# The residual stream, the output products, the embedding and the norms of a macaron decoder layer turned from tokens on partitions to channels on partitions

### What is the reference?

```python
def layer(x, p_emb, ...):
    h = x + 0.5 * rmsnorm(swiglu(rmsnorm(x, ffn1_pre_g), ffn1_w_gate, ffn1_w_up, ffn1_w_down), ffn1_post_g)
    n = rmsnorm(h, mix_pre_g)
    proj = n @ w_in                                  # b_a | c_a | h_a | u | v, 512 columns each
    y_a = b_a * causal_dwconv(c_a * h_a)             # group A, short gated convolution
    v_n = rmsnorm(v per head)                        # group B, mixing inside chunks of 128 tokens
    y_b = u * (tril(w_s) @ v_n + b_s)
    y = concat(rmsnorm(y_a), rmsnorm(y_b)) @ w_out
    h = h + rmsnorm(y, mix_post_g)
    h = h + 0.5 * rmsnorm(swiglu(rmsnorm(h, ffn2_pre_g), ffn2_w_gate, ffn2_w_up, ffn2_w_down), ffn2_post_g)
    h = h + rmsnorm(sigmoid(h @ ple_w_gate) * (p_emb @ ple_w_proj), ple_post_g)
    return h, new_conv, v_cur
```

### Which lines change?

`h` is held with channels on partitions, in blocks of 128 channels. The down, output, gate and embedding products now keep a 128x128 block of weights stationary and move a tile of tokens; their tiles are 384, 384, 384 in the first pass, 512, 256, 256 in the second (embedding 512, 384, 128). The sum of squares over channels, now over partitions, is a product with a matrix of ones, eight matmuls for a tile, which leaves the sum on every partition; ScalarE makes the reciprocal root of the whole tile. Gains become a scalar per partition. The transposing DMAs, the loads of `x` by rows and of gains by broadcasts are gone; `y` is stored by channels and turned on the host. In the second pass the first FFN does two heads by the plain product and nine pairs by the seven-product scheme, where it did three and eight. The token sums of that scheme are made by quarters, earlier in gate/up.

The core of the diff (left out: the same turn in the loads and stores, the room for the intermediates, the places of the banks, the calls of the new functions in the mixer and gate/up):

```diff
@@ -73,6 +72,9 @@
         self.half = 64 * len(rows)
         self.nsub = 2 if self.half > 512 else 1
         self.sw = self.half // self.nsub
+        self.out_tiles = tiles if idx == 0 else [(0, 512), (512, 256), (768, 256)]
+        self.ple_tiles = tiles if idx == 0 else [(0, 512), (512, 384), (896, 128)]
+        self.no, self.np = len(self.out_tiles), len(self.ple_tiles)
...
@@ -88,12 +99,15 @@
 
     def heads(self, ffn):
 
-        return 2 if ffn else 3
+        return 2 if ffn else (3, 2)[self.idx]
...
-        def token_block(key, lhs, nk, f0, outs, first, final):
-
-            if final:
-                for k in range(nk):
-                    for hf, out in enumerate(outs):
-                        o = (k % 4) * 1024 + 512 * hf
-                        ins = pe.matmul(out, lhs(k), slot(f0 + k // 4)[:, o:o + 512], start=(k == 0), stop=(k == nk - 1))
...
-        def down(P, ffn):
-
-            p, st = P.idx, (D1, D2)[ffn]
...
+        def post_stat(P, st, ti, c):
+            p, w = P.idx, P.out_tiles[ti][1]
+            if c == 0:
+                bank(("post", p, st, ti), act_post.done("ln", p, st, ti))
+                summing.add(place["post", p, st, ti])
+            if c == 7:
+                summing.remove(place["post", p, st, ti])
+            pe.wait_ge(*act_post.done("sq", p, st, ti, c))
+            pe.matmul(bank_ap(place["post", p, st, ti])[:, 0:w], ones_t[:], sq_t[:, c % 2, 0:w], start=(c == 0),
+                      stop=(c == 7), skip_group_check=True).then_inc(*pe_norm.up("post", p, st, ti, c))
+
+        def pre_stat(P, st, ti, i):
+            p, w = P.idx, P.out_tiles[ti][1]
+            if i == 0:
+                bank(("pre", p, st, ti), act_pre.done("ln", p, st, ti))
+                summing.add(place["pre", p, st, ti])
+            if i == 3:
+                summing.remove(place["pre", p, st, ti])
+            pe.wait_ge(*act_pre.done("sq", p, st, ti, i))
+            for m in range(2):
+                ins = pe.matmul(bank_ap(place["pre", p, st, ti])[:, 0:w], ones_t[:], squares_at(P, st, ti, i)[:, m, 0:w],
+                                start=(i + m == 0), stop=(i + m == 4), skip_group_check=True)
+            ins.then_inc(*pe_norm.up("pre", p, st, ti, i))
+
+        def out_stage(P, st):
+
+
+            p = P.idx
+            ffn = {D1: 0, WO: None, D2: 1}[st]
+            nk = 8 if st == WO else NFF
+            f0 = 44 * p + {D1: F_DOWN[0], WO: F_OUT, D2: F_DOWN[1]}[st]
+            o = 3 if st == D1 else 4
+            for ti, (c0, w) in enumerate(P.out_tiles):
+                final = ti == P.no - 1
+                kh = 0 if st == WO else 16 if ti == 0 else 12 if final else 0
+                outs = {}
+
+                def multiply(c, k):
+                    lhs = slot(f0 + k // 4)[:, (k % 4) * 1024 + 128 * c:(k % 4) * 1024 + 128 * c + 128]
+                    rhs = nT_t[:, k, c0:c0 + w] if st == WO else hmid[:, k, c0:c0 + w]
+                    return pe.matmul(outs[c][:, 0:w], lhs, rhs, start=(k == 0), stop=(k == nk - 1), skip_group_check=True)
+
+                if st == WO:
+                    pe.wait_ge(*dve_norm.done(p, P.within(c0, w)[0]))
+                if st != WO and ti == 0:
                     pe.wait_ge(*dve_st.done(p, ffn, LAST_PAIR - 2, P.nsub - 1, "h12", 0))
-                if i == 4:
+                for i in range(kh // 4):
+                    if ti == 0:
+                        landed(f0 + i)
+                    for c in range(8):
+                        if i == 0:
+                            outs[c] = bank(("out", p, st, ti, c), act_post.done("z", p, st, ti, c))
+                        for k in range(4 * i, 4 * i + 4):
+                            ins = multiply(c, k)
+                    if final:
+                        ins.then_inc(*pe_tok.up("slot", f0 + i))
+                if st != WO and ti == 0:
+                    landed(f0 + 4)
+                    landed(f0 + 5)
                     pe.wait_ge(*dve_st.done(p, ffn, LAST_PAIR, P.nsub - 1, "h12", 0))
-                for b in range(3):
-                    if i == 0:
-                        outs[b] = pair(("tok", p, st, b), dve_post.done("scale", p, st, b))
-                    for hf, out in enumerate(outs[b]):
-                        for k in range(4 * i, min(4 * i + 4, NFF)):
-                            o = (k % 4) * 1024 + 512 * hf
-                            ins = pe.matmul(out, hmid[:, k, b * 128:(b + 1) * 128], slot(f0 + i)[:, o:o + 512],
-                                            start=(k == 0), stop=(k == NFF - 1), skip_group_check=True)
-                    if i == 5:
-                        ins.then_inc(*pe_tok.up(p, st, b))
-            for b in range(3, P.nb):
-                out = pair(("tok", p, st, b), dve_post.done("scale", p, st, b))
-                token_block((p, st, b), lambda k: hmid[:, k, b * 128:(b + 1) * 128], NFF, f0, out, False, b == P.nb - 1)
+                for c in range(8):
+                    if not kh:
+                        outs[c] = bank(("out", p, st, ti, c), act_post.done("z", p, st, ti, c))
+                    for k in range(kh, nk):
+                        if st == WO and ti == 0 and c == 0 and k % 4 == 0:
+                            landed(f0 + k // 4)
+                        ins = multiply(c, k)
+                    ins.then_inc(*pe_tok.up(p, st, ti, c))
+                    if c >= 1:
+                        post_stat(P, st, ti, c - 1)
+                    if st != D2 and ti >= 1 and o <= c < o + 4:
+                        pre_stat(P, st, ti - 1, c - o)
+                    if st == WO and ti == 0 and c == 2:
+                        statistic(P, P.nt - 1, 1)
+                post_stat(P, st, ti, 7)
 
...
+        def ple_stat(P, ti, c):
+            p, w = P.idx, P.ple_tiles[ti][1]
+            if c == 0:
+                bank(("ple", p, ti), act_ple.done("ln", p, ti))
+                summing.add(place["ple", p, ti])
+            if c == 7:
+                summing.remove(place["ple", p, ti])
+            pe.wait_ge(*act_ple.done("sq", p, ti, c))
+            pe.matmul(bank_ap(place["ple", p, ti])[:, 0:w], ones_t[:], sq_t[:, c % 2, 0:w], start=(c == 0),
+                      stop=(c == 7), skip_group_check=True).then_inc(*pe_norm.up("ple", p, ti, c))
+
+        def embedding(P):
+            p = P.idx
+            f0 = 44 * p
+            for ti, (c0, w) in enumerate(P.ple_tiles):
+                for to in P.outs_of(c0, w):
+                    pe.wait_ge(*dve_pre.done("cast", p, to))
+                for c in range(8):
+                    out = bank(("gate", p, ti, c), act_ple.done("sig", p, ti, c))
+                    for k in range(8):
+                        if ti == 0 and c == 0 and k % 4 == 0:
+                            landed(f0 + F_GATE + k // 4)
+                        a = (k % 4) * 1024 + 128 * c
+                        ins = pe.matmul(out[:, 0:w], slot(f0 + F_GATE + k // 4)[:, a:a + 128], nT_t[:, k, c0:c0 + w],
+                                        start=(k == 0), stop=(k == 7), skip_group_check=True)
+                    ins.then_inc(*pe_ple.up("gate", p, ti, c))
+                    out = bank(("emb", p, ti, c), dve_ple.done("prod", p, ti, c))
+                    if ti == 0 and c == 0:
+                        landed(f0 + F_EMB)
+                        pe.wait_ge(*pt_in.done(p, (1, 0)[p]))
+                    for k in range(2):
+                        a = k * 1024 + 128 * c
+                        ins = pe.matmul(out[:, 0:w], slot(f0 + F_EMB)[:, a:a + 128], pT_v[:, k, c0:c0 + w],
+                                        start=(k == 0), stop=(k == 1), skip_group_check=True)
+                    ins.then_inc(*pe_ple.up("emb", p, ti, c))
+                    if c >= 2:
+                        ple_stat(P, ti, c - 2)
+                ple_stat(P, ti, 6)
+                ple_stat(P, ti, 7)
+                if (p, ti) == (0, 1):
+                    x_stat(1, 0)
 
         pe.wait_ge(*pool_set.done("ones"))
         warm_up(110)
...
-        def post(P, st, b, c, j0):
-            p = P.idx
-            s = stat_post[p, st, b]
-            act.wait_ge(*pe_tok.done(p, st, b))
-            act.activation(out=junk_of(b, j0), in_=k8(pair_of("tok", p, st, b)[:]), func=AF.Square,
-                           accum_out=s[:, 0:1]).then_inc(*act_post.up("sum", p, st, b))
-            ladder(act_post, (p, st, b), s, c, D)
-
...
+        def post_block(P, st, ti, c):
+
+            p, w = P.idx, P.out_tiles[ti][1]
+            b = bank_of("out", p, st, ti, c)[:, 0:w]
+            act.wait_ge(*pe_tok.done(p, st, ti, c))
+            if c >= 2:
+                act.wait_ge(*pe_norm.done("post", p, st, ti, c - 2))
+            elif ti >= 1:
+                act.wait_ge(*pe_norm.done("post", p, st, ti - 1, c + 6))
+            elif p == 1 and st == D1:
+                act.wait_ge(*pe_norm.done("ple", 0, PASSES[0].np - 1, 7))
```

(209 more changed lines are left out.)

699 lines of the change are left out of this document (210 added, 489 removed).

### What did one profiled run look like?

The page is one execution under the profiler, slowest core; times in us unless marked ns, Lnnn a source line. Parts: engine busy times, 40 slices in busy tenths (PEclk is TensorE's granted clock), DMA queues, the critical chain, the costliest instruction groups (busy, mean ns, idle before and its releaser), DMA issues.

```text
span 1267.3 us, 21870 instructions; the slowest of 8 cores (1262.1 to 1267.3 us)
## 1 busy us (share of the span) xinstructions
PE 1227.1 (97%) x6873; PEld 665.3 (52%) x6952; DVE 769.6 (61%) x1186; ACT 556.1 (44%) x1215; POOL 94.2 (7%) x185
## 2 busy tenths in 40 slices
PE   8999999999999999999999999999999889999996
PEld 6567774455545677754444444444444334444443
DVE  3367761557688677734357667615567957771447
ACT  3335541444457355522168254414444724441237
POOL 2000010001000000010010000100010000001000
PEclk9999999999999999999999999999999999999999
DMA  9498449219824445468179975592496254548613
GB/s 210 95 219 185 71 72 146 50 26 178 137 46 79 89 76 88 73 104 143 31 155 266 230 114 82 86 149 48 86 166 117 53 98 68 95 76 138 116 25 133
DMA packets 88495, 140.08 MB, mean 111 GB/s; under 512 B 58304, under 2 KB 58560, under 8 KB 87872
## 3 DMA queue, kind: packets, MB, share of 16 engines
q0 software_dynamic: 25296, 90.25, 45.1%
q1 hardware_dynamic: 63088, 48.43, 14.7%
HBM read 206.03 MB, written 9.51 MB: 170 GB/s over the span
## 4 chain that ended last, share of the span: by engine, by line
PE 85%; DVE 6%; ACT 3%; issue 3%; DMA 2%; DVEq 0%; SPq 0%; ACTq 0%
PE ps L439 34%; PE ps L508 18%; PE ps L528 9%; PE ps L544 8%; PE ps L411 5%; PE ps L416 5%; PE ps L497 3%; PE ps L575 1%; DMA nT<-nbr 1%; PE ps L628 1%; DMA h<-xT 1%; DVE nT L1023 1%; DVE big L1026 1%; DVE nbr L1023 1%; DVE big L1023 1%
## 5 line engine op out<-in xcount | busy, mean ns | idle before, releaser
L439 PE MATMUL ps<-nT,ring 128*128 128x288 bf16 (+1 forms) x1622 | 269.5, 318 | 11.4 <-DVE big L1026 6.8
L439 PEld LDWEIGHTS ps<-nT,ring 128*128 128x128 bf16 x1632 | 159.2, 98 | 106.0 <-issue 17.3
L439 PE MATMUL ps<-ring 128*128 128x288 bf16 (+1 forms) x1215 | 205.6, 318 | 0.5
L508 PE MATMUL ps<-ring,big 128*128 128x512 bf16 x776 | 170.8, 379 | 0.8
L1463 POOL DMA_DIRECT2D ring<-w x170 | 89.9, 537 | 1074.4 <-PE ps L439 418.6
L1026 DVE TENSOR_TENSOR zsc<-ps,gains 128x1024 f32<-128x1024 f32 x51 | 62.2, 1220 | 171.3 <-ACT big L789 171.1
L439 PEld LDWEIGHTS ps<-ring 128*128 128x128 bf16 x1224 | 120.5, 98 | 69.1
L1026 DVE TENSOR_TENSOR zsc<-ps,zsc 128x288 f32<-128x288 f32 (+2 forms) x208 | 110.4, 545 | 50.6 <-PE ps L439 26.8
L789 ACT ACTIVATE big<-ps 128x1024 bf16<-128x1024 f32 x51 | 51.7, 1014 | 203.6 <-PE ps L528 104.5
L748 ACT ACTIVATE zsc<-ps 128x288 f32<-128x288 f32 (+1 forms) x204 | 95.7, 472 | 80.5 <-PE ps L439 61.7
L508 PEld LDWEIGHTS ps<-ring,big 128*128 128x128 bf16 x792 | 77.5, 98 | 93.4
(11 more groups left out here) (121 smaller groups left out, 1130.5 us busy)
## 6 DMA issues: line engine op xcount, KB each, us to landing
ring<-w POOLq DMA_DIRECT2D x170, 512.0 KB, 11.6
h<-x SPq DMA_DIRECT2D x17, 512.0 KB, 17.6
gains<-gain SPq DMA_DIRECT2D x12, 512.0 KB, 7.7
y<-big SPq DMA_DIRECT2D x12, 512.0 KB, 10.6
big<-xT SPq DMA_DIRECT2D x2, 2048.0 KB, 16.4
h<-xT SPq DMA_DIRECT2D x2, 1536.0 KB, 13.7
y<-zsc SPq DMA_DIRECT2D x4, 512.0 KB, 8.4
h<-xT SPq DMA_DIRECT2D x2, 768.0 KB, 6.7
```

The costliest lines, as they stand in the source:

```text
L439: ins = pe.matmul(out, weight[:, m, 128 * k:128 * k + 128], tokens[:, k0 + k, :], start=(start and k == 0), stop=(k == 3), skip_group_chec ...
L508: ins = pe.matmul(out, lhs(k), slot(f0 + k // 4)[:, o:o + 512], start=(k == 0), stop=(k == nk - 1))
```

### How long did it take before?

| what | before |
| --- | --- |
| time, median of 3 runs | 1268.07 us (1267.82 to 1269.18) |
| the profiled execution, its own time | 1268.59 us |
| its span, slowest core | 1267.3 us (the 8 cores: 1262.1 to 1267.3) |
| mean granted TensorE clock of that core | 0.994 |
| VectorE busy | 769.6 us (61%) |
| ScalarE busy | 556.1 us (44%) |
| weight loads of TensorE, overlapping its matmuls | 665.3 us (52%) |
| chain that ended last | PE 85%, DVE 6%, ACT 3%, issue 3%, DMA 2% |

### What happened to the run time?

Change in run time: +9.1%.

The changed kernel takes 1385.2 us, the median of the executions in which no die ran at a lower granted clock (two in which one did took 1516 and 1611 us), against 1268.62 us before on the same chip: a ratio of 1.0915, 95% interval 1.0894 to 1.0937, so 9.2% slower, or 116.6 us. The profiled execution's own time is 1385.27 us and its span 1383.9 us on the slowest core; the granted TensorE clock is 0.983 there (0.994 before).

A forecast was written before the change was run, and what follows sets the result against it. The prediction took TensorE to bound the kernel: 1268 + 44 (sums) - 2 (one head less) - 8 (removed waits) + 28 (new waits) = 1330 us. It predicted 1328 us, range 1302 to 1350.

The forecast's parts named there:

- The term for the sums: On TensorE, eight matmuls with ones per tile for each of six norms: 23.4 us first pass, 20.7 second, together 44 us.
- What is given back: On TensorE, time saved: 1.7 us for one plain head less in the second pass, 8 us for removed waits.
- one head less: In the second pass, one plain head less gives back 8 x 0.216 = 1.7 us.
- waits that end: Transposing DMAs held the plain gate product for 3.8 us; with other waits 8 us put back in all.
- The term for new waits: New TensorE stops at tile ends, behind D2, in the output product and at the second pass's start: 28 us, half guessed.
- the last sum of a tile: The last sum follows ScalarE's square at once: about 0.8 us with hand-overs at each of 18 tiles, 14 us.
- In the output product 4 us: In the output product, ScalarE and VectorE have little slack: some 4 us of new waits.
- In the embedding 6 us: Behind D2 VectorE adds a whole tile before the first embedding product, holding that stage's banks: about 6 us over both passes.
- the start of the second pass: At the start of the second pass, new waits add some 4 us.

### Why was the prediction wrong?

The prediction said 1328 us, 1302 to 1350; the kernel took 1385.2 us. The direction held, the size did not.

**The main cause.** With the residual's channels on partitions, a norm's sum is a matmul with ones, and so stands in TensorE's own program order: product, ScalarE's square, sum, ScalarE's root, VectorE's passes, the return of accumulator banks and of the rooms (buffers) for ScalarE's copies, next product. A run in which seven of eight of these matmuls moved only 64 columns, TensorE waited for no square, VectorE for no root, and no sum's bank for the root's logarithm, took 1291.7 us instead of 1385.2: 93.5 of the 116.6 us were gone. About 31 us of these are columns of sums (a sum of 384 columns takes 0.16 us in the chain, one of 64 columns 0.03); the other some 62 us are hand-overs, with the stretches of lower clock behind them. Taken away alone, the columns were worth 21.5 us, the wait for squares 34 us, the wait for the root 27 us.

**The term for the sums was right.** Prediction: eight matmuls for each of six norms and every tile, 44 us at 0.163 us for 384 columns and 0.216 us for 512. The trace has them at 0.16 us for 384, and TensorE, 97% busy before, had few gaps to hide them in: narrowing them alone to 64 columns, about 31 us of columns less, made the kernel 21.5 us faster.

**What is given back was nearly right.** Prediction: 2 us for one head less and 8 us for waits that end. Gate/up, both passes and both FFNs, went from 608.7 to 596.9 us with 2.2 us of new sums in it, so it gives 14 us back. The transposing DMAs had held TensorE for only 3.8 us; its waits for VectorE in the seven-product scheme, 9.3 us before, are gone as well.

**The term for new waits failed: 28 us forecast, 86 us measured** (all stage differences but gate/up's, without the sums). It priced the stops one by one, as if each tile's sum cost one square of ScalarE at its end and the rest ran beside the next tile.

- For the last sum of a tile 14 us were forecast, 0.8 us at each of the 18 tiles of down and output products. That price held: TensorE stood 0.6 to 0.7 us before it in each of the 12 tiles of the down products. But these alone took 26 us beyond their sums. Their idle time grew by 15 us; beside the last sums it holds waits of 1.5 and 1.6 us for a sum's bank and of 1.9 us for weights. The other 11 us count as busy and were not taken apart.
- In the output product 4 us were forecast; it got 19 us. TensorE stood 9.0 us there for squares of the products and 5.2 us for banks that a sum held until the root's logarithm had read it. A tile of 256 tokens holds 8 x 8 matmuls of 0.109 us, 7 us; with columns and squares taken away, the logarithm of such a tile still came 14.6 us after that of the tile ahead, because it stands behind copies that wait for VectorE to give back their rooms, and TensorE stood 6.58 us for that bank. With root and bank taken away too, and the rooms as they were, the stage took 68.1 us, before the change 66.3.
- In the embedding 6 us were forecast, for VectorE's work on the last tile behind D2; it got 40 us. That stop itself was near the forecast, 6.6 us in the first pass and 2.1 in the second. Missed altogether were the last two sums of each tile (waits of 0.5 to 0.8 us each) and the first of the next (1.4 to 3.3 us); in all TensorE stood 25.8 us before this stage's sums. In the last tile, 128 tokens wide, four blocks took 0.87 us for eight matmuls, twice the 0.44 of its first blocks, at a granted clock of 0.50. With VectorE's wait for the root taken away alone the stage took 113.7 us instead of 133.3, 5.6 us of that behind the last matmul.
- For the start of the second pass 4 us were forecast. Its first gate/up took 142.9 us against 141.9, though one plain head less gives 1.7 us back: some 3 us, near the forecast.
- The granted clock was left out. The trace has the embedding's matmuls of the two passes at a granted clock of 0.95 (over 64.6 us) and 0.91 (over 57.3 us), where it was 1.00 before; by these figures that is, as an estimate, at most some 8 us. Behind the 6.6 us stop eight matmuls took 2.56 us instead of 1.30 us, the lower of the two levels (granted 0.50 from 680.9 to 687.7 us). The Trainium skill, "TensorE: Matmul & The Clock Gate" (HAM oscillation — how this bites in real kernels), says that pauses of TensorE bring its clock down, so that the work behind them starts cold; the trace agrees, with these two numbers.

**How far the waits hide each other.** Without the wait for squares 42 us of waits vanished from TensorE's list, and the time fell by 34 us: some 20 us more of waits for banks took their place. That is why the single effects do not show the whole: only in the run that took away columns, squares, root and bank together was the output product back near its old length. The Trainium skill, "Perfetto Trace Analysis" (Optimization Strategy), reads a gap that repeats on the engine that should be full as a possible sign of too few buffers for the next tile; the trace agrees as far as the bank goes: with columns, squares and root taken away TensorE still waited 26 us for the sums' banks, and with these free at once the time fell by 25 us.

**What stays open.** 23 us over the kernel before remain with all four taken away, about 13 us of them columns of sums that were kept. The embedding there is still 20 us longer than before; its last, narrow tile (a wait of 4.1 us in its trace) and the sum for the next pass's norm (waits of 4.3 us) were not tried alone. Nor was a kernel with the norms right and two sets of rooms; whether it would be as fast as before is not shown.

### What carries over to other kernels?

Ask on which engine a reduction lands before turning a layout: here a sum along a row, which ScalarE made beside its square, became matmuls on the engine that was already 97% busy, 44 us that can be counted from the rows beforehand. Then follow one tile's norm around all engines until its rooms and banks are free, and set that length beside the time in which the bounding engine makes the next tile; where it is as long, look in the list of waits for the bank or room that the engine stands for. Here it was the bank of the sum: with columns, squares and root taken away, freeing it at once was worth 25 us. Whether a second set of rooms would have helped as well is not shown. When a wait is taken away, read the list of waits again, since the next one in the ring may have been hidden behind it.

### What was not expected of the hardware?

The turned products cost no more for their columns: matmuls of 256 columns with a new 128x128 block of weights each ran at 0.109 us and those of 128 columns at 0.055 us, in proportion to the 0.216 us of 512. And a sum over 64 columns between two such rows took 0.03 us where the sums were narrowed, weights of ones included.
